# Unused products of ones on TensorE in three waits of a decoder layer

### What does this kernel compute?

```python
def layer_fwd(x, c, conv_buf, ssm_state, gla_state, p, w_router, router_bias):
    ...
    h = rms_norm(x, p['norm1_w']) * (1 + sc1) + sh1
    z, xbc, dt, q, k, v, r, glr, ga, gb = jnp.split(h @ p['w_in'], IN_OFFSETS, axis=-1)
    ...
    lg = jax.nn.log_sigmoid((glr @ p['gla_gate_up'] + p['gla_gate_b']).astype(f32)) / GLA_TAU
    ...
    mixed = (gate_a * branch_a + gate_b * branch_b) @ p['w_out']
    x = x + g1 * mixed
    h2 = (rms_norm(x, p['norm2_w']) * (1 + sc2) + sh2).reshape(bt * s, D_MODEL)
    comb = route(h2, w_router, router_bias)
    y_moe = moe_ffn(h2, comb, p['w_exp_gate'], p['w_exp_up'], p['w_exp_down']).reshape(bt, s, D_MODEL)
    x = x + g2 * y_moe
    ...

def moe_ffn(h, comb, wg, wu, wd):
    out = jnp.zeros_like(h)
    for e in range(N_EXPERTS):
        ye = (jax.nn.silu(h @ wg[e]) * (h @ wu[e])) @ wd[e]
        out = out + comb[:, e:e + 1].astype(h.dtype) * ye
    return out
```

### Which lines change?

Before each of the three waits TensorE computes a number of products of a 128x128 matrix of ones with itself, all into the same place of a PSUM bank that nothing reads before it is written anew: 44 ahead of the low-rank gate's input, 72 ahead of the router's input, 40 ahead of the first 128 sorted tokens. They wait for nothing, and nothing waits for them. Nothing else is changed.

```diff
+            def keep_busy(bank, n):
+
+                for _ in range(n):
+                    pe.matmul(bank[:, 0:P], ones, ones, start=True, stop=True)
+
             def h_ready(n):
                 pe.wait_ge(s_h, n)
                 pe.wait_ge(s_mp, KT * n)
...
+            keep_busy(b[4], 44)
             h_ready(1)
             pe.wait_ge(s_ld1, 16 * 2)
             for k in range(KT):
...
             for t in range(5, 8):
                 square_sum(t)
 
+            keep_busy(b[4], 72)
             h_ready(2)
             for k in range(KT):
                 q = k % 4 * QUAD
...
             with pe.If(few(pe)):
                 pe.wait_ge(s_tmc, 12)
+                keep_busy(b[3], 40)
                 turn_tokens(0)
                 pe.wait_ge(s_htc, 7)
                 pe.wait_ge(s_hev, 1)
```

### What did one profiled run look like?

The page is one execution under the profiler, slowest core; times in us unless marked ns, Lnnn a source line. Parts: engine busy times, 40 slices in busy tenths (PEclk is TensorE's granted clock), DMA queues, the critical chain, the costliest instruction groups (busy, mean ns, idle before and its releaser), DMA issues.

```text
span 1075.5 us, 20191 instructions
## 1 busy us (share of the span) xinstructions
PE 984.3 (92%) x8512; PEld 751.5 (70%) x8512; DVE 381.1 (35%) x794; ACT 234.8 (22%) x474; POOL 151.6 (14%) x235
## 2 busy tenths in 40 slices
PE   4799999999989899999999999996589999999970
PEld 2567666666766566666666777665589999999960
DVE  3210234677244986756640701116010010100105
ACT  2220122233252223242251200015120110110003
POOL 0000132352010253423300000002100000000004
PEclk9799999999899999999999999996799999999995
DMA  9743444565353546656542633430749999999954
GB/s 377 296 156 118 154 160 139 199 221 188 113 197 128 207 163 219 219 202 198 188 144 90 258 132 120 157 111 26 267 167 399 393 411 403 399 411 397 407 178 142
DMA packets 47443, 238.02 MB, mean 221 GB/s; under 512 B 6832, under 2 KB 11472, under 8 KB 24080
## 3 DMA queue, kind: packets, MB, share of 16 engines
q1 hardware_dynamic: 43232, 229.80, 57.4%
q0 software_dynamic: 1472, 5.24, 1.5%
q10 hardware_dynamic: 2672, 2.04, 0.6%
HBM read 212.31 MB, written 24.75 MB: 220 GB/s over the span
## 4 chain that ended last, share of the span: by engine, by line
PE 84%; DVE 4%; DMA 4%; ACT 3%; issue 3%; POOL 1%; SPq 0%; ACTq 0%; POOLq 0%; DVEq 0%
PE pjB L775 15%; PE pjA L775 14%; PE states L1241 11%; PE pjA L1133 6%; PE pjB L1133 6%; PE states L1244 5%; PE pjA L1241 3%; PE pjB L1241 3%; DMA ring<-in_w 2%; PE pjB L1244 2%; PE states L784 1%; PE pjA L1244 1%; PE bank L1097 1%; PE states L1112 1%; PE bank L866 1%
## 5 line engine op out<-in xcount | busy, mean ns | idle before, releaser
L775 PE MATMUL pjB<-hF,ring 128*128 128x320 f32 x640 | 184.5, 442 | 0.4 <-ACT regA L1437 0.4
L775 PE MATMUL pjA<-hF,ring 128*128 128x320 f32 x640 | 182.6, 439 | 0.0
L775 PEld LDWEIGHTS pjB<-hF,ring 128*128 128x128 f32 x640 | 121.7, 194 | 53.2 <-issue 6.9
L775 PEld LDWEIGHTS pjA<-hF,ring 128*128 128x128 f32 x640 | 120.3, 192 | 54.0 <-issue 8.2
L1244 PE MATMUL states<-ring,oF 128*32 128x384 f32 x1392 | 154.8, 491 | 0.0
L1241 PE MATMUL states<-ring,oF 128*32 128x128 f32 x1392 | 154.8, 273 | 0.0
L1241 PEld LDWEIGHTS states<-ring,oF 128*32 128x32 f32 x1392 | 150.7, 110 | 2.5 <-issue 2.5
L2351 DVE TENSOR_TENSOR oF<-oF,states 128x384 f32<-128x384 f32 x16 | 8.9, 555 | 167.8 <-PE states L1244 167.8
L2139 DVE TENSOR_TENSOR G<-G 128x320 f32<-128x320 f32 x32 | 47.0, 1508 | 0.0
L784 PE MATMUL states<-ring,scF 128*32 128x256 f32 x384 | 29.1, 426 | 17.7 <-DMA ring<-in_w 15.5
L1244 PE MATMUL pjB<-ring,hF 128*32 128x384 f32 x384 | 44.7, 491 | 0.0
(11 more groups left out here) (418 smaller groups left out, 1382.3 us busy)
## 6 DMA issues: line engine op xcount, KB each, us to landing
ring<-in_w SPq DMA_DIRECT2D x173, 1024.0 KB, 7.4
G<-in_ss SPq DMA_DIRECT2D x16, 512.0 KB, 4.0
out_ss_new<-G SPq DMA_DIRECT2D x16, 512.0 KB, 2.7
G<-csd SPq DMA_DIRECT2D x16, 320.0 KB, 3.5
yd<-hF SPq DMA_DIRECT2D x16, 288.0 KB, 6.1
G<-in_sg SPq DMA_DIRECT2D x4, 1024.0 KB, 6.6
out_sg_new<-G SPq DMA_DIRECT2D x16, 256.0 KB, 2.8
regA<-xd SPq DMA_DIRECT2D x1, 1536.0 KB, 8.8
```

Of the source, the lines that this page charges most:

```text
L775: mm = pe.matmul(pj[g % 2][:, 0:T], w[:, k, half * P:half * P + P], hF[:, k, :], start=(k == 0), stop=(k == KT - 1))
```

### How long did it take before?

| | |
|---|---|
| time, median of 3 | 1074.62 us (1074.15 to 1079.66) |
| profiled execution, its own time | 1077.44 us |
| its span | 1075.5 us |
| TensorE busy | 984.3 us (92%) |
| TensorE's weight loads (beside its products) | 751.5 us (70%) |
| VectorE, ScalarE, GpSimd busy | 35%, 22%, 14% |
| mean granted clock of TensorE | 0.955 |
| chain that ended last, by engine | PE 84%, DVE 4%, DMA 4%, ACT 3%, issue 3%, POOL 1% |

### What did the forecast say?

The prediction took TensorE to bound the kernel around all three insertions, so a longer or shorter wait moves the end one for one. Terms of about +4.9, +4.4 and -3.1 sum to +6.2 us: 1081 us, range 1076 to 1085.5.

### Did it help?

New time over old: 1.0061, so slower.

The changed kernel takes 1080.32 us (median of 20 runs; the kernel before, run 20 times beside it, 1074.68 us). The ratio is 1.0061 with a 95% interval of 1.0043 to 1.0079: slower by 0.6%. The ratio goes by fast runs alone, so a run of 2053.03 us before and one of 1104.53 us after (mean clock 0.931) are not in it, and it is not quite the quotient of the two medians.

A forecast was written before the change was run, and what follows sets the result against it.

The forecast's parts named there:

- The price of a product: In all three batches: 0.22 us per product at full clock, so 44, 72 and 40 take 9.8, 16.0 and 8.9 us.
- The way to the other side: All three batches: a product costs 0.11 us, so they about fit; about -6.5 us, 1068 us; faster by over 0.5%: 0.07.
- The first wait: Ahead of the low-rank gate's input: the batch overruns by 6.0 to 8.8 us, the clock gives 2.85 back; about +4.9 us.
- The second wait: Ahead of the router's input: the batch overruns by 6.2 us, the clock gives about 1.8 back; +4.4 us.
- nothing follows: Behind the first routing step after the router: no further gain or loss was counted in the +4.4 us.
- The third wait: Ahead of the first sorted tokens: the batch ends some 1 to 2 us before they land, the clock stays up; -3.1 us.

The follow-up runs named there:

- run 20: Not a label but a count: the kernel before was run 20 times beside the changed kernel, median 1074.68 us.

### Why was the prediction right in sign and size, and which of its steps missed?

Forecast was 1081 us, slower by 6.2 us; measured was 1080.32 us, slower by 5.6 us in the medians (ratio 1.0061, 1.0043 to 1.0079).

**The main cause.** Two of the three batches are longer than their waits, and TensorE takes its instructions in order, so the awaited product stands behind the unused ones. The 44 products filled a wait of 3.81 us and ended 8.4 us after the gate's input was ready; the 72 filled a wait of 9.82 us and ended 6.1 us after the router's input. With the first batch alone the kernel took 1.0037 times as long as before (1.0006 to 1.0068), with the second alone 1.0046 (1.0018 to 1.0074). With 8, 42 and 36 products in place of 44, 72 and 40 the ratio was 0.9982 (0.9949 to 1.0015). So it is the length of the batches past their waits that costs the time; with fewer products, which end about when their waits do, no slowdown is left, and the interval allows 0.15% at the most.

**The price of a product: right.** The forecast took 0.22 us from four full products of the same shape in 0.89 us. The 72 products took from 721.32 to 737.49 us, 0.225 us each. The way to the other side that the forecast named, half that price, is thereby out. The Trainium skill, "FP8 and Floating Point Precision", section "TensorE Precision Notes", gives float32 products four passes through the array. This case's trace agrees: by an estimate from that page, with one column for each clock of 2.4 GHz, four passes of 128 columns are 0.213 us, beside 0.225 measured. Eight products of 320 columns take 4.31 us from start to start, 0.539 us each, so each further column costs 1.64 ns, which is 3.9 such clocks.

**The first wait: about right.** Forecast was an overrun of 6.0 to 8.8 us and 2.85 us back, about +4.9; measured were 8.4 us and 2.80 us (the product and the projection tile took 5.63 us instead of 8.43). From the last conditioning product to the second projection tile the change took 24.22 us; the three kernels without a first batch took 19.50, 19.54 and 20.45: +3.8 to +4.7. That is less than 8.4 minus 2.8, as in the trace of the changed kernel the input was ready 7.6 us after the last conditioning product began, in the one before 8.6. The forecast did not look at the next wait: before, TensorE took up ScalarE's copy of the gate's product at 46.6 us, and the copy was ready only at 45.1 us, so by this trace a batch that fits could win 1.5 us there and not 2.85.

**The second wait: the size was off, and the step that failed is that nothing follows.** The overrun was forecast at 6.2 us and is 6.1; the return up to the first routing step was forecast at 1.8 and is 1.7 (4.73 us before, 3.01 after). But the forecast stopped there, and put what follows at nothing. With the second batch alone the granted clock fell among the later token blocks, to 0.76 and 0.92 in two stretches that had run at 1.00, and they took 8.21 and 17.91 us instead of 6.83 and 16.51: 2.8 us lost. From the last square sums to the second expert this kernel took 87.45 us instead of 80.81: +6.6 where +4.4 was forecast. Why the clock fell there is not shown.

**The third wait: the size at the tokens was right, two conditions missed.** The forecast said that the batch would end 1 to 2 us before the tokens landed, that the clock would then stay up, and that 3.1 us would be saved. At the tokens the saving is there: 12.69 us instead of 15.65 to the second block, 3.0 us. But the batch did not end ahead of the tokens. It starts only when ScalarE's last copies are done (0.77 us of wait ahead of it). With all three batches the tokens were also ready sooner, 28.3 us after the router's product began instead of 29.6, and the batch overran by 0.2 us. With this batch alone TensorE came to the wait 1.7 us later, as its clock had fallen to 0.53 in the transposes ahead of it; the batch overran by 0.7 us, so 2.3 us were won. With all three batches the clock fell again behind the second token block: from that block to the second expert the kernel took 24.94 us instead of 23.34, and only 1.4 of the 3.0 us were left by then. The time of the kernel with the third batch alone (ratio 0.9999, 0.9968 to 1.0029) can't tell a small gain from none.

**Why higher clock brought so little.** The mean clock rose from 0.955 to 0.977 and the kernel became slower, as two batches overran. Beside that the traces show three things. Unused products run at full clock too and count in that mean. Where the awaited work was not bound by TensorE the return ended in another wait: with 8 products at the gate, TensorE finished its projection tile early and then stood 2.91 us for a copy by ScalarE, which spent 8.11 us issuing one DMA ahead of it. And the clock fell again later: behind the router TensorE waited 3.87 us for the ranks (1.75 before), and the transposes after it ran at 0.50 (747.5 to 750.1 us), where they had run at 1.00. That the longer wait brought the clock down is not shown, as with the third batch alone the same transposes ran at 0.53 behind a wait of 1.74 us. The Trainium skill, "TensorE: Matmul & The Clock Gate", section "HAM oscillation — how this bites in real kernels", describes such an oscillation, idle gaps after which each burst starts at the low clock. This case's trace agrees for the router's wait before the change, with 0.50 from the first product behind it; behind the wait for the ranks after the change the first products still ran at 1.00, and the clock fell 1.1 us later.

**What stays open.** That the total came within 0.6 us of the forecast is in part luck. The sum of the stretches with batches is +8.5 us in the pair of traces (4.7 at the gate, 3.8 from the last square sums to the second expert), where the forecast's terms add up to +6.2; the medians differ by 5.6 and the interval reaches from 4.6 to 8.5. Between the two places the traces differ by 6.7 us the other way, with the granted clock from 250 to 350 us at 0.93 before and 1.00 after; the traced run of the kernel before was also one of its longer ones, 2.8 us above its median, and that of the changed kernel 1.4 us below. That clock was 1.00 in both traces with the long first batch and 0.93 to 0.97 in the four others. It does not follow that the late start of the projection keeps the clock up there. The largest dip before, 0.51 from 280 to 290 us, was missing also with 8 products at the gate, where the projection went on as early as without a batch (its second tile at 47.75 us). And with the first batch alone the kernel took from 1071.46 us at a mean clock of 0.966 to 1079.68 us at 0.960, so dips, wherever they lie, come and go from run to run with a late start as well. It was not settled. Behind the second expert all six traces took 272.4 to 273.0 us, so from there on nothing was made up or lost again, as the forecast had it.

### What carries over to other kernels?

Work put into a wait of an engine that runs in order must end before the wait does: price it by a row of the same shape, type and clock, and compare with the wait and with the moment in which the engine reaches it. A higher clock behind the wait is worth only what the next wait leaves of it, so follow the chain past the first faster stretch, and read the clock there as well. A gain of 2 or 3 us in a kernel whose runs spread by 14 us is read from stretches of the trace; the median hardly shows it.

### What was not expected of the hardware?

- The granted clock fell among the token blocks in all three traces with a batch ahead of the router (0.89, 0.76 and 0.74 in the stretch behind the second block) and in none of the three without one (1.00 each); the order of work there was the same. With one trace of each kernel the cause is not shown.
- The granted clock also fell with TensorE busy throughout: from 280 to 290 us in the kernel before it was 0.51, beginning in a group of products of 32 columns, and in three of the six traces the same work ran at 1.00.
- The same stretch without any changed instruction, from the second projection tile to the last square sums, took 666.4 to 673.1 us in six traces, and the granted clock from 250 to 350 us was between 0.93 and 1.00.
- ScalarE was held 8.11 us by issuing one small DMA (8 KB) at the start, with 8 products at the gate, while the DMA engines were full (share 1.01). In all six traces this issue took 6.0 to 8.5 us and ended between 44.4 and 44.7 us.
